# Prologue of a diffusion-trunk kernel: six modulation buffers, and half of x loaded and turned later

### What is the reference?

```python
mod = jax.nn.silu(cond) @ ada_w + ada_b          # ada_w: 1024 x 6144, cond for context and latent
shift1, scale1, gate1, shift2, scale2, gate2 = jnp.split(mod[:, None, :], 6, axis=-1)
h = rmsnorm(x, norm1_g) * (1 + scale1) + shift1
proj = h @ w_in
# per head: q, k, v = silu(short_conv(proj columns)), 5 taps; beta = sigmoid(..); g = log decay
# gated_delta_chunked(q, k, v, beta, g, s0) in both directions
```

### Which lines change?

- The first set of modulation weights uses six buffers, two of them in words that are free until the projection's sums; later sets use six as well, two in the words of x, which are free once all of x is turned.
- Tiles 5 to 8 of x (2 MB) are loaded behind the first set and behind three weights of head 0; they are normalised later and turned after the first six units of the projection.
- The second half is modulated as it leaves the banks, split between VectorE and ScalarE; before, it was copied out and modulated in place.
- The third unit of k runs ahead of the rows of the decays and of six pieces of the third set. ScalarE copies the rows of the decays out. Head 0's taps of k run ahead of the last three taps of v.
- The decays and the cached states of a head are counted by semaphores of their own; some other semaphores are merged.

```diff
         def load_ada(sp, n):
             g, k = n // KD, n % KD
-            if n >= NSLOT:
-                sp.wait_ge(sem("ada_used"), n - NSLOT + 1)
-            sp.dma_start(ada_slot[n % NSLOT], a["ada_w"][0, k * P:(k + 1) * P, g * SET:(g + 1) * SET]).then_inc(sem(f"ada_in{n % NSLOT}"), 16)
+            to, s = ada_slot_of(n)
+            free = ada_free(n)
+            if free is not None:
+                sp.wait_ge(sem("ada_used"), free + 1)
+            if n >= KD and s >= NSLOT:
+                sp.wait_ge(sem("xT_filled"), X_TURNS)
+            sp.dma_start(to, a["ada_w"][0, k * P:(k + 1) * P, g * SET:(g + 1) * SET]).then_inc(sem(f"ada_in{s}"), 16)
...
+        early_slot = [arena[:, T_SUMS + i * SET:T_SUMS + (i + 1) * SET] for i in range(2)]
+        late_slot = [x_words[:, 2048 + T + i * SET:2048 + T + (i + 1) * SET] for i in range(2)]
+        NLATE = NSLOT + 2
+
+        ADA_SLOT = [0, 1, 2, 3, 4, 5, 0, 1] + [(2, 3, 0, 1, 4, 5)[i % NLATE] for i in range((N_SETS - 1) * KD)]
...
             load_x(sp, 4)
-            load_ada(sp, 0)
-            load_x(sp, 5)
-            load_x(sp, 6)
-            load_ada(sp, 1)
-            load_x(sp, 7)
-            load_x(sp, 8)
-            for n in range(2, KD):
+            for n in range(KD):
                 load_ada(sp, n)
+            sp.wait_ge(sem("ada_used"), KD - 2)
             load_w(sp, 0, 0)
             load_w(sp, 0, 2)
             load_w(sp, 0, 1)
+            for t in range(5, NT):
+                load_x(sp, t)
...
-            for n in range(KD, N_SETS * KD):
+            for n in range(KD, N_SETS * KD - 2):
                 load_ada(sp, n)
+            sp.wait_ge(sem("pj_filled"), FIRST.index("q2") + 1)
+            load_w(sp, 1, 0)
+            sp.wait_ge(sem("pj_filled"), FIRST.index("v2") + 1)
+            load_w(sp, 1, 2)
+            for n in range(N_SETS * KD - 2, N_SETS * KD):
+                load_ada(sp, n)
+            sp.wait_ge(sem("pj_filled"), len(FIRST))
+            load_w(sp, 1, 1)
...
         def pe_modulation(pe):
             pe.wait_ge(*at_step("silu_c_ready"))
             ada_set(pe, 0, range(0, 1))
-            for k in range(KD):
+            for k in range(KH):
                 turn_latent(pe, 0, k)
-            ada_set(pe, 0, range(1, 3))
-            turn_latent(pe, 1, 0)
-            turn_latent(pe, 1, 1)
-            for k in range(3, KD):
-                ada_set(pe, 0, range(k, k + 1))
-                turn_latent(pe, 1, k - 1)
+            ada_set(pe, 0, range(1, 2))
+            for k in range(KH, KD):
+                turn_latent(pe, 0, k)
+            ada_set(pe, 0, range(2, KD))
             pe.wait_ge(*at_step("part0_ready"))
             turn_part(pe, banks[7], part[0]).then_inc(*reach("mod1_T"))
-            turn_latent(pe, 1, KD - 1)
...
+        def second_out_act(act):
+            for k in range(1, KD, 2):
+                j = N_CTX + KD + k
+                act.wait_ge(sem("xT_filled"), j + 1)
+                nc.scalar.activation(hT3[:, k, CTX + 512:T], banks[2 + j % XB][:, 0:512], ACT.Identity,
+                                     scale=amp3[:, 1, k:k + 1], bias=modT3[:, 1, k:k + 1]).then_inc(sem("hT_by_act"), 1)
+
+        def second_out_dve(dve):
+            for k in range(0, KD, 2):
+                j = N_CTX + KD + k
+                dve.wait_ge(sem("xT_filled"), j + 1)
+                nc.vector.tensor_scalar(hT3[:, k, CTX + 512:T], banks[2 + j % XB][:, 0:512], amp3[:, 1, k:k + 1], modT3[:, 1, k:k + 1],
+                                        ALU.mult, ALU.add).then_inc(sem("hT_by_dve"), 1)
...
             unit()
             unit()
             ada_set(pe, 1, range(0, 3))
             unit()
             unit()
+            for k in range(KD):
+                turn_latent(pe, 1, k)
             h_all(pe)
             pe_beta_alpha(pe)
             ada_set(pe, 1, range(3, 6))
...
             pe_decay_sums(pe)
             pe_shift2(pe)
-            ada_set(pe, 2, range(0, 4))
+            ada_set(pe, 2, range(0, 2))
+            unit()
             pe_decay_rows(pe)
-            unit()
-            ada_set(pe, 2, range(4, 8))
+            ada_set(pe, 2, range(2, KD))
             pe_gate2(pe)
...
-            for t in range(3, NT):
-                x_square(act, t)
-            for k in range(KD):
+            x_square(act, 3)
+            x_square(act, 4)
+            for k in range(1, KD, 2):
                 latent_out_act(act, k)
             act.wait_ge(*at_step("modT_ready"))
-            x_out(act, BY_VECTOR)
-            act.wait_ge(sem("hT_by_act"), KD)
-            modulate_act(act, 0)
+            x_out(act)
+            modulate_act(act)
             evacs("q0")
-            modulate_act(act, 1)
-            evacs("q1", "v0", "v1", "k0", "k1", "q2")
+            for t in range(5, NT):
+                x_square(act, t)
+            evacs("q1", "v0", "v1", "k0", "k1")
+            second_out_act(act)
+            evacs("q2")
             act_beta(act)
             act_softplus(act)
             evacs("v2")
             act_decays(act)
             evacs("k2")
+            act_decay_rows(act)
...
             dve.sem_inc(sem("pj_added"), 1)
-            convolve(2)
+            convolve(0, 0, 1)
             dve_beta(dve)
             dve_decay(dve)
             dve_part(dve, 1)
-            convolve(2)
+            convolve(0, 2, 3)
             dve_decay_sums(dve)
             dve_shift2(dve)
-            convolve(2)
-            dve_decay_rows(dve)
-            convolve(7)
+            convolve(0, 4)
+            dve_decays(dve)
+            convolve(2, 0, 1)
+            convolve(1, 0, 1, 2, 3)
             dve_part(dve, 2)
-            convolve(2)
+            convolve(1, 4)
+            convolve(2, 2, 3, 4)
             dve_gate2(dve)
             dve4_first(dve)
...
             def decay_arguments(d):
-                dve.wait_ge(sem(f"head_in{d}"), 32 * h + 32)
+                dve.wait_ge(sem(f"decay_in{d}"), 16 * h + 16)
```

More of the change, by code:

```diff
@@ L39 @@
 EPS = 1e-6
+X_TURNS = 2 + 2 * KD
 OFF_POOL = 0
@@ L224, in build, with ada_slot_of, ada_free @@
         MOD_BANK = banks[1]
+        x_words = x_all.rearrange("p t d -> p (t d)")
+        early_slot = [arena[:, T_SUMS + i * SET:T_SUMS + (i + 1) * SET] for i in range(2)]
+        late_slot = [x_words[:, 2048 + T + i * SET:2048 + T + (i + 1) * SET] for i in range(2)]
+        NLATE = NSLOT + 2
+        ADA_SLOT = [0, 1, 2, 3, 4, 5, 0, 1] + [(2, 3, 0, 1, 4, 5)[i % NLATE] for i in range((N_SETS - 1) * KD)]
+        def ada_slot_of(n):
+            s = ADA_SLOT[n]
+            return (ada_slot + (early_slot if n < KD else late_slot))[s], s
+        def ada_free(n):
+            before = [m for m in range(n) if ADA_SLOT[m] == ADA_SLOT[n]]
+            return before[-1] if before else None
         def load_ada(sp, n):
             g, k = n // KD, n % KD
-            if n >= NSLOT:
-                sp.wait_ge(sem("ada_used"), n - NSLOT + 1)
-            sp.dma_start(ada_slot[n % NSLOT], a["ada_w"][0, k * P:(k + 1) * P, g * SET:(g + 1) * SET]).then_inc(sem(f"ada_in{n % NSLOT}"), 16)
+            to, s = ada_slot_of(n)
[5 more added lines that the diff above has]
+            sp.dma_start(to, a["ada_w"][0, k * P:(k + 1) * P, g * SET:(g + 1) * SET]).then_inc(sem(f"ada_in{s}"), 16)
         def small_loads(act):
@@ L280, in ada_set @@
                 n = g * KD + k
-                pe.wait_ge(sem(f"ada_in{n % NSLOT}"), 16 * (n // NSLOT + 1))
+                slot, s = ada_slot_of(n)
+                pe.wait_ge(sem(f"ada_in{s}"), 16 * (1 + ADA_SLOT[:n].count(s)))
                 for j in range(NCG):
-                    last = nc.tensor.matmul(MOD_BANK[CG * j:CG * (j + 1), 0:512], silu3[:, k, :], ada_slot[n % NSLOT][:, 512 * j:512 * (j + 1)],
+                    last = nc.tensor.matmul(MOD_BANK[CG * j:CG * (j + 1), 0:512], silu3[:, k, :], slot[:, 512 * j:512 * (j + 1)],
                                             start=(k == 0), stop=(k == KD - 1))
@@ L298, in build, with x_out @@
         N_CTX = len(CTX_TURNS)
[L299 to L305, removed]
+        BY_DVE_OUT, BY_ACT_OUT = N_CTX + KD // 2, KD // 2
+        def x_out(eng):
+            eng.wait_ge(sem("hT_by_dve"), BY_DVE_OUT)
+            eng.wait_ge(sem("hT_by_act"), BY_ACT_OUT)
         def turn_ctx(pe):
@@ L315, in turn_latent @@
             j = N_CTX + half_ * KD + k
-            if j >= XB:
-                x_out(pe, j - XB + 1)
+            if half_ == 0 and k >= 2:
+                before = k - XB
+                if before < 0:
+                    pe.wait_ge(sem("hT_by_dve"), before + N_CTX + 1)
+                elif before % 2 == 0:
+                    pe.wait_ge(sem("hT_by_dve"), N_CTX + before // 2 + 1)
+                else:
+                    pe.wait_ge(sem("hT_by_act"), before // 2 + 1)
+            elif half_ == 1 and k >= XB:
+                if k % 2 == 0:
+                    pe.wait_ge(sem("hT_by_dve"), BY_DVE_OUT + KD + KH + (k - XB) // 2 + 1)
+                else:
```

(101 more changed lines are left out.)

29 lines of the change are left out of this document (11 added, 18 removed).

### Where does the old version spend its time?

The page is one execution under the profiler, slowest core; times in us unless marked ns, Lnnn a source line. Parts: engine busy times, 40 slices in busy tenths (PEclk is TensorE's granted clock), DMA queues, the critical chain, the costliest instruction groups (busy, mean ns, idle before and its releaser), DMA issues.

```text
span 2378.8 us, 39734 instructions
## 1 busy us (share of the span) xinstructions
PE 2297.4 (97%) x14208; PEld 1681.5 (71%) x14208; DVE 1110.7 (47%) x2161; ACT 928.5 (39%) x2437; POOL 372.8 (16%) x270
## 2 busy tenths in 40 slices
PE   6999999999999999999999999779999999999997
PEld 3456666665756666665644444579999999999997
DVE  3587787868686877766336317710010000100003
ACT  4173746465563747465321133213222232222323
POOL 2040413122230404132100000000011100011101
PEclk9999999999999999999999999889999999999999
DMA  9710212120201202121442322368868888688885
GB/s 351 257 42 21 70 38 70 38 70 18 90 18 42 66 20 70 29 70 41 174 166 90 136 89 98 143 229 293 289 232 279 285 292 294 239 267 285 292 292 211
DMA packets 198882, 362.31 MB, mean 152 GB/s; under 512 B 9082, under 2 KB 72519, under 8 KB 195723
## 3 DMA queue, kind: packets, MB, share of 16 engines
q1 hardware_dynamic: 191994, 341.73, 41.2%
q0 software_dynamic: 6528, 19.47, 3.2%
q10 hardware_dynamic: 273, 0.11, 0.0%
HBM read 320.63 MB, written 40.65 MB: 152 GB/s over the span
## 4 chain that ended last, share of the span: by engine, by line
PE 91%; DVE 4%; DMA 2%; issue 1%; ACT 1%; SPq 0%; DVEq 0%; POOLq 0%; POOL 0%; ACTq 0%
PE bank L823 23%; PE bank L2537 21%; PE bank L2551 11%; PE bank L2150 5%; PE bank L1887 5%; PE bank L809 3%; PE bank L1031 2%; PE bank L801 2%; PE bank L1905 2%; PE bank L1023 2%; PE bank L1089 2%; PE bank L1100 1%; PE bank L1105 1%; PE bank L1016 1%; PE bank L1104 1%
## 5 line engine op out<-in xcount | busy, mean ns | idle before, releaser
L823 PE MATMUL bank<-arena 128*128 128x512 f32 x1344 | 679.5, 607 | 0.9
L2537 PE MATMUL bank<-arena 128*128 128x144 f32 x4096 | 512.6, 286 | 3.1 <-ACT arena L2571 3.1
L2537 PEld LDWEIGHTS bank<-arena 128*128 128x128 f32 x4096 | 509.3, 190 | 3.2 <-ACT arena L2571 3.2
L2644 DVE TENSOR_TENSOR arena<-arena,bank 128x144 f32<-128x144 f32 x128 | 39.1, 306 | 697.4 <-ACT arena L2585 697.4
L823 PEld LDWEIGHTS bank<-arena 128*128 128x128 f32 x1344 | 215.7, 191 | 87.9 <-issue 86.5
L2551 PE MATMUL bank<-arena 128*128 128x144 f32 x2048 | 257.3, 286 | 0.7 <-DVE arena L2644 0.7
L2551 PEld LDWEIGHTS bank<-arena 128*128 128x128 f32 x2048 | 253.8, 189 | 1.9 <-DVE arena L2644 0.9
L2585 ACT ACTIVATE arena<-bank 128x144 f32<-128x144 f32 x128 | 37.5, 293 | 460.5 <-PE bank L2537 460.5
L1031 PEld LDWEIGHTS bank<-arena 128*128 128x128 f16 x1296 | 97.1, 98 | 157.9 <-issue 139.8
L1209 ACT ACTIVATE arena<-bank 128x384 f16<-128x384 f16 (+1 forms) x360 | 159.7, 493 | 105.7 <-PE bank L1031 94.5
L1294 DVE SCALAR_TENSOR_TENSOR arena<-arena 128x1156 f32<-128x1156 f32 x96 | 150.1, 1563 | 1.3
(11 more groups left out here) (327 smaller groups left out, 3071.3 us busy)
## 6 DMA issues: line engine op xcount, KB each, us to landing
arena<-in_exp_w_gate SPq DMA_DIRECT2D x32, 2048.0 KB, 10.2
arena<-in_exp_w_up SPq DMA_DIRECT2D x32, 2048.0 KB, 15.1
arena<-in_exp_w_down SPq DMA_DIRECT2D x32, 2048.0 KB, 10.8
arena<-in_w_in SPq DMA_DIRECT2D x52, 512.0 KB, 5.4
arena<-in_ada_w SPq DMA_DIRECT2D x24, 1024.0 KB, 8.1
side_dram<-arena SPq DMA_DIRECT2D x20, 576.0 KB, 4.2
arena<-g_dram SPq DMA_DIRECT2D x16, 576.0 KB, 4.2
arena<-in_x_sample SPq DMA_DIRECT2D x16, 512.0 KB, 5.8
```

Of the source, the lines that this page charges most:

```text
L823: ins = nc.tensor.matmul(bank[:, 0:LH], w[:, k, :], x[:, k, :], start=(k == 0 and job[2] in "127"), stop=(k == KH - 1), skip_group_check=( ...
L2537: last = nc.tensor.matmul(banks[3 + f % 2][:, m * CAP:(m + 1) * CAP], w_unit[2 * half + m][:, k, col:col + P], xsT[:, k, :], start=(k == 0 ...
```

### What were the times without the change?

| | before |
|---|---|
| median of 3 runs | 2383.14 us (2380.79 to 2383.86) |
| profiled execution | 2380.56 us, span 2378.8 us |
| TensorE (PE) busy | 2297.4 us, 97% |
| VectorE (DVE) busy | 1110.7 us, 47% |
| ScalarE (ACT) busy | 928.5 us, 39% |
| granted TensorE clock, mean | 0.99 |
| TensorE's share of the chain that ended last | 91% |
| PE busy, 0 to 20 and 20 to 40 us | 8.08 and 13.67 us |
| DMA share, same stretches | 0.91 and 1.05 |

### What did the forecast say?

Transfers bound the kernel until the first projection, then busy TensorE and its idle hand-over to the head loop. The 5.2 us head start is given back almost whole, 2 us gained in all: 2381.0 us, range 2377.8 to 2384.2.

### Faster or slower?

New time over old: 1.0022, so close to no change.

| | before | after |
|---|---|---|
| median of 20 runs each, taken in alternation | 2381.89 us | 2386.55 us |
| profiled execution | 2380.56 us, span 2378.8 us | 2389.61 us, span 2387.9 us |
| TensorE (PE) busy | 2297.4 us | 2303.3 us |
| granted TensorE clock, mean | 0.990 | 0.986 |
| TensorE's share of the chain that ended last | 91% | 89% |

The ratio is 1.0022, with a 95% interval of 1.0016 to 1.0028: the changed kernel is slower, by 4.7 us. One of the 20 executions after ran at a mean granted clock of 0.556 and took 4009.67 us; the ratio leaves it out. About 7.4 us of the 9.05 are there at 132 us, as TensorE's instructions show when they are matched one by one.

What follows compares the result with a forecast made beforehand.

Steps and rivals of the forecast that it cites:

- head start of 5.2 us: First projection: four x tiles queue behind the modulation pieces, so the last piece arrives about 5.2 us earlier, projections starting near 35.2 us.
- 2 us gained where the loop over the heads begins: Start of the head loop: the point at 129.19 us, the turning of k, should move to about 127 us.
- the forecast of this hand-over: Hand-over to the head loop: k's convolution ends earlier, three v taps run before release, expected near 117.8 instead of 119.06 us.
- The wait of 3.58 us for the states: Before the turning of k: the decays no longer wait 3.58 us for the states.
- the six-buffer order keeps later pieces off the path: Later modulation sets: six buffers should keep their pieces off the path; no separate size given.
- The turns on the path: Between projections on busy TensorE: eight turns of x cost 4.4 us, plus 0.8 us for the last eviction before the beta product.
- The forecast's other case: Slower, about 2386 us, if pieces needing all x turned and late x tiles each held TensorE several microseconds; chance of slower 0.07.

### Why was the prediction wrong?

The forecast was 2381.0 us, no change within 0.2%: a head start of 5.2 us, given back to the turns of x, and 2 us gained where the loop over the heads begins, counted from the 2383.14 us of three runs. Measured were 2381.89 us before (20 runs) and 2386.55 us after, a ratio of 1.0022.

**Main cause: three taps of v run ahead of VectorE's release of the loop over the heads.** The release, the signal on which the engines take up the loop, came at 122.47 us instead of 115.36. With these taps put back ahead of k's, into 4.54 us in which VectorE idled, it came 4.85 us earlier, and the kernel took 2383.29 us instead of 2386.55: 3.3 of the 4.7 us lost, and a ratio to the kernel before whose interval (0.9996 to 1.0015) holds 1.

The step that failed is the forecast of this hand-over: the release at 117.8 instead of 119.06 us, and with it the turning of k (normalised by VectorE, then transposed on TensorE) at about 127 instead of 129.19 us. The two times of the release are not of the same event. At 119.06 us TensorE takes up the loop, behind the silu of k. The 117.8 us fit a sum over VectorE's queue: its next operation behind the last modulation sum began at 112.09 us, and one tap of k and three of v, 1.44 us each, give 117.85. But VectorE's release had stood at 115.36 us. By the forecast's own sum it came about 2.4 us later, not 1.3 us earlier, and GpSimd's sums and VectorE's decays both start at it. Measured was 122.47 us: the last modulation sum, on which k's last tap waits, also came 4.3 us late (115.80 instead of 111.49 us), behind TensorE, which was already 3.91 us late at the beta product, where the forecast had it level.

From the release to the turning of k the forecast left 9.2 us; 12.53 us passed, after 13.83 us before. The wait of 3.58 us for the states was gone, as forecast. But GpSimd's sums run in this stretch, and beside them nine decays took 7.79 us (6.52 us before), while the same nine took 1.85 us in a run in which GpSimd was held idle. So the turning came at 135.00 us, and TensorE had waited 3.84 us for it. With v's taps put back the release came at 117.62 us, where the forecast had it, and the turning at 129.89 us, not 127. Holding GpSimd's sums back instead left the time at 2387.20 us, since they then slowed the next decays.

The Trainium skill (SBUF — State Buffer, Who interferes with whom) states that VectorE and GpSimd share a pair of ports, and that where a VectorE instruction uses this pair too, the engine that issues first holds it for its whole instruction while the other is blocked. The trace agrees in direction (nine decays took 7.86 us beside seven sums that took 9.00 us, against 1.85 us alone); no run here shows the port itself.

**The head start was 2.7 us at the first projection, not 5.2, and 0.6 us after four units.** The forecast moved the pieces of the modulation weights and left everything else at its speed. Of the missing 2.5 us, 1.15 lie in the last piece, multiplied 4.05 instead of 5.2 us earlier. It came 3.6 us behind the one before it, where the others came 2.5 us apart; three weights of head 0 are issued while it is under way, and the transfer rate falls from 419 to 300 GB/s in that stretch. That this is the reason was not tried by itself. The rest (0.88 us in that piece's products and about 0.5 us in the turning behind them), and 2.14 us in the four units (20.18 instead of 18.04 us), is the clock in this execution: with the turns taken out of the gaps, TensorE was busy 2.12 of 5 us there, and the granted clock went from 1.00 (2.4 GHz) to 0.50 (1.2 GHz) from about 29.5 to 43 us. The turns had not been free filling only; they had also kept the clock up. With idle work in the gaps, and the program's length a whole block longer, the clock stayed at 1.00 and the four units took 18.04 us.

The Trainium skill (TensorE: Matmul & The Clock Gate, What's actually happening) says that the array's clock is gated by how busy TensorE has been, and the trace agrees: the clock fell behind gaps that the turns had filled, and stayed up with idle work in them.

**Even so, keeping the clock up did not by itself win the time back.** The kernel with the gaps filled took 2385.77 us, 0.8 us less than the changed kernel, although q's last unit and the turning of k came 1.8 us earlier in its trace; the intervals (1.0007 to 1.0025, and 1.0016 to 1.0028) overlap and would allow such a gain, too. Of 2.75 us gained at the end of the four units 1.8 us were left at q's last unit; a new wait of 0.68 us for a piece of the second set took most of the rest.

**That the six-buffer order keeps later pieces off the path failed by a little.** Two buffers of the second set lie in the words of x and wait until all of x is turned, at 73 us; their second piece made TensorE wait 0.79 us. With the second set in the other four buffers that wait was gone. That edit, the filling and the order of the taps together gave 2379.76 us, 0.9993 of the kernel before (0.9984 to 1.0002), 3.5 us below the order of the taps alone; how these 3.5 us divide between the clock and the late pieces is not shown.

**The turns on the path were priced right.** The forecast had 4.4 us for eight turns and 0.8 us for the last eviction; the trace shows 3.66 and 0.92 us. The forecast's other case, slower (about 2386 us, if pieces and tiles that come late each held TensorE for several microseconds), had the right time by luck: the late pieces held TensorE for 0.8 us.

### What carries over to other kernels?

Work that fills another engine's waiting is not always free to move: look at what the clock does in the gap that it leaves and at which engine is released by the work it is put in front of. At a hand-over between stages, compare a forecast time only with the time of the same event on the same engine, follow the release signal itself and everything that starts with it, since an engine off the path (here GpSimd) can slow the one on the path. Before idle instructions are put ahead of a loop as an experiment, compare the instruction fetches of both programs, or the run measures the loop's place.

### What did the hardware show that was not expected?

Fifty small transposes ahead of the loop made the kernel 8.3 us slower (2394.82 against 2386.55 us), though the prologue up to q's last unit was no slower. The instruction fetches of queue 8 went from 36 to 90, all 54 in the six further passes of the loop over the heads, and TensorE paused 1.95 and 1.63 us at the start of the first two of them with nothing else to wait for; over all of them such pauses add up to 10.0 us. With 128 filling operations the fetches were 37 and the pause was gone (2385.77 us).

The Trainium skill (Runtime: NRT & Kernel Launch, Instruction fetch mechanics) gives TensorE 128 KiB for instructions in blocks of 16 KiB, which is eight. The trace agrees on the block (0.59 MB in 36 fetches), and nine fetches in each pass of the loop fit a body that came to lie across nine.
